# A two-block layer kernel: one broadcast on the GpSimd DMA queue moves ahead of the weight additions

## The chip, the cores and the metric

The kernel runs on one core of a Trainium2 chip. The metric is device time of one execution in microseconds (us); the time before is 983.12 us, the median of 3 runs (982.36 to 985.15). Times inside the kernel are counted from the start of the profiled span.

## The reference

One launch computes two layers in float32 on 512 tokens of width 1024. The first block normalises, projects, pools, runs an attention with forget gates over 8 heads, and projects back. The second block modulates with six vectors that come from a small matrix product, runs two attentions, and ends in a feed-forward part:

```python
mod = c_act @ w_ada[l] + b_ada[l]
sh1, sc1, gt1, sh2, sc2, gt2 = [m[:, None, :] for m in jnp.split(mod, 6, axis=-1)]
...
x = x + gt1 * (mixed @ w_o[l])
h = rmsnorm_2(x, g_norm2[l]) * (1.0 + sc2) + sh2
x = x + gt2 * (jnp.square(jax.nn.relu(h @ w1[l])) @ w2[l])
```

`w1` is 1024 x 4096 and `w2` is 4096 x 1024. Here only `gt2` matters, the gate of the last line, and the product with `w2`.

## The kernel before

Every float32 matrix is split in two parts, an upper and a lower one, and every product is made of three matrix multiplications (L2092 to L2094). Weights come in units of 128 x 2048 floats, 1 MB each, into four places `raw` (three, and `raw3`). For each unit ScalarE writes the upper part `wh` in four chunks (L698), VectorE writes the lower part `wl` in four chunks (L1237), and TensorE multiplies. `wh` and `wl` have two places, so a unit can be split only when the unit two before it has been multiplied.

The feed-forward part starts at about 636 us and runs in quarters q = 0 to 3 over the 4096 hidden channels. A quarter first makes 8 tiles of hidden values from 4 units of `w1` (the function `hidden`), of which ScalarE takes the relu (L1154) and the square (L1170). Quarters 0 to 2 then use 7 products in the manner of Strassen, in the order `PRODUCTS = (1, 2, 7, 6, 5, 3, 4)`, instead of 8 plain ones. Product 6 needs the sum of three blocks of `w2` and products 7, 5 and 4 need sums or differences of two. The blocks are added by transfers: SyncE loads one block to a place (L549), and GpSimd issues a transfer of another block of `w2` that adds to what is there (`add`, L2071, `accum_op=ALU.add`). Each quarter has five such additions, named here by their order:

- add 1: on place a0, the second block of product 7
- add 2: on place a1, the second block of product 6
- add 3: on place a1 again, once add 2 has landed, the third block of product 6
- add 4: on place a2, once product 1 has been split, which used that place; for product 5
- add 5: on place a1, once product 6 has been split; for product 4

ScalarE waits for these transfers just before it splits the unit (L695). SyncE's loads go on a queue of their own and wait for `wl` of earlier units, each time the one whose place they fill.

The gate `gt2` takes another way. VectorE has `mod` ready long before. When ScalarE has squared hidden tile 5 of quarter 0 it writes columns 40 to 47 of `mod` to DRAM in two transfers of 4-byte elements (L1192, semaphore `g1`). GpSimd's function `gate(1)` waits for both (`g1` at 32) and issues one transfer that spreads the row over 128 partitions into `gt[:, 1, :]` (L2002). In the kernel before it is called behind the five additions of quarter 0. Its first reader is VectorE in quarter 3 (L1890). `gate(0)` does the same for `gt1` in an earlier stage, from rows that GpSimd writes itself (L1995). GpSimd works its list in order: while it waits for one semaphore, nothing behind is issued.

Of the kernel before, what the change touches and what calls it, by code (L numbers as in the profile page):

```python
# [88 lines left out]
def pieces_of(heads):  # L89

    out = []
    for n, h in enumerate([*heads, None]):
# [9 lines left out]
        for x in scores:  # L102
# [13 lines left out]
           gate=3, oh_fg=4, ol_fg=5)  # L116
# [13 lines left out]
def program(nc, x, xcols, wall, wf, poolw, params, fng, wada, crow_in, rel, out):  # L130
# [32 lines left out]
    with ExitStack() as ctx:  # L163
# [381 lines left out]
        def _(e):  # L545
# [25 lines left out]
            def twice(p):  # L571

                _, _, *keys = stacks(p)
                for i, k in enumerate(keys):
                    if i < 2:
                        e.wait_ge(a["kh"], 8 + 2 * p + i + 1)
                    else:
                        e.wait_ge(v["kl"], 2 * p + i - 1)
                    par = 64 * (i % 2)
                    e.dma_start(k[64 - par:128 - par, :].bitcast(F32),  # L580
                                k[par:par + 64, :].bitcast(F32)).then_inc(d[f"kd{p % 2}"], 16)
# [104 lines left out]
        def _(e):  # L686
# [127 lines left out]
            def keys(p, src, parts=(0, 1)):  # L814
                _, _, *upper = stacks(p)
                if p == 4:
                    e.wait_ge(v["tile"], 48)
                for i in parts:
                    rows, other = slice(64 * i, 64 * i + 64), slice(64 - 64 * i, 128 - 64 * i)
                    for r in (rows, other) if p < 4 else (rows,):  # L820
                        dst = upper[i][r, :]
                        if p < 4:
                            dst = dst.rearrange("p (a b) -> p a b", a=2)
                        e.activation(dst, src[rows], ACT.Copy).then_inc(a["kh"], 1)
# [21 lines left out]
            def turned(h, j):  # L846
                _, ph, _, _, _ = head(h)
                rows, w_ = (128 if j >= 0 else META), 512 - 128 * max(j, 0)
                bk, _ = turn_bank[n_turn(h, j)]
                e.wait_ge(t["turn"], n_turn(h, j))  # L850
                if h == 8:
                    e.wait_ge(v["xn1"], 4)
                elif h > 0:
                    e.wait_ge(t["value"], n_turn(h - 1, j))
                elif j < 0:
                    e.wait_ge(g["const"], 14)
                e.activation(ph[0:rows, PT[j]:PT[j] + w_], bank[bk][0:rows, 0:w_], ACT.Copy).then_inc(a["turn"], 1)  # L857
# [1083 lines left out]
        def _(e):  # L1941
# [56 lines left out]
            def gate(s_):  # L1998
                e.wait_ge(d[f"g{s_}"], 32)
                if s_ == 0:  # L2000
                    e.wait_ge(v["tile"], 40)
                e.dma_start(gt[:, s_, :], gates[s_:s_ + 1, :].to_broadcast([128, D])).then_inc(d["gt"], 16)  # L2002
# [58 lines left out]
            for i in range(4):  # L2061
                r = sm[:, 144 + i:145 + i]
                e.wait_ge(a["nsq"], 8 + 5 + i)
                e.tensor_scalar(r, sm[:, 136 + i:137 + i], EPS, sm[:, 140 + i:141 + i], ALU.add,
                                ALU.add).then_inc(g["rs3"], 1)
                e.wait_ge(g["rs3"], 2 * i + 1)
                e.tensor_tensor(r, r, half[:, 0:1], ALU.pow).then_inc(g["rs3"], 1)

            def add(q, m, i):

                e.dma_start(raw_at(i), wall[W_MLP + 8 * q + 4 + m], accum_op=ALU.add).then_inc(d[f"wa{i}"], 16)  # L2071


            for q in range(3):
                o, (a0, a1, a2, a3) = W_MLP + 11 * q + 4, places[q]
                e.wait_ge(d[f"w{a0}"], 16 * n_load[o + 2])
                add(q, 2, a0)
                e.wait_ge(d[f"w{a1}"], 16 * n_load[o + 3])
                add(q, 2, a1)
                e.wait_ge(d[f"wa{a1}"], 192 + 16 * n_add[o + 3] - 16)  # L2080
                add(q, 0, a1)
                e.wait_ge(v["wl"], 4 * o + 4)
                add(q, 2, a2)
                e.wait_ge(v["wl"], 4 * (o + 3) + 4)
                add(q, 3, a1)
                if q == 0:
                    gate(1)

        @block.tensor
        def _(e):  # L2090
# [597 lines left out]
```

## Time and profile before

| what | value |
|---|---|
| median of 3 runs | 983.12 us |
| the profiled execution | 983.12 us |
| its span, first to last instruction | 981.3 us |
| TensorE busy | 959.3 us, 98% |
| VectorE busy | 686.3 us, 70% |
| ScalarE busy | 538.6 us, 55% |
| GpSimd busy | 83.2 us, 8% |
| mean granted TensorE clock | 0.998 |

The span is 1.8 us shorter than the time of the same execution. Busy shares are averages over all stages. In the rows, PE is TensorE, PEld its weight load, DVE VectorE, ACT ScalarE, POOL GpSimd and SP SyncE; a q behind the name is that engine's issue of a transfer. L12 is line 12 of the kernel before.

### The profile page before, as it was taken

How to read it: one execution, taken by the hardware profiler on the slowest of the kernel's cores; microseconds unless marked ns; L12 is line 12 of the kernel's file. 1: busy time of each engine (PE TensorE's matmuls, PEld its weight loads, DVE VectorE, ACT ScalarE, POOL GpSimd, SP SyncE). 2: the span in 40 equal slices, each digit the busy share in tenths (PEclk: the TensorE clock that was granted, in tenths of full speed). 3: DMA queues.
4: the chain of work that ended last, by engine and by line, in shares of the span. 5: the costliest groups of instructions: out<-in, count | busy, mean ns of one | idle time of the engine just before them, and what ended most of it. 6: DMA issues, size and time to landing. Idle time of an engine off the chain costs nothing.

```text
span 981.3 us, 13125 instructions
## 1 busy us (share of the span) xinstructions
PE 959.3 (98%) x4712; PEld 800.2 (82%) x4712; DVE 686.3 (70%) x1269; ACT 538.6 (55%) x1053; POOL 83.2 (8%) x173
## 2 busy tenths in 40 slices
PE   8999999999999999999989999999999999999998
PEld 7878998878888888777777887788888888888886
DVE  6487888868788759767668886966644853774773
ACT  6448777753223345489877563446645634644520
POOL 4000001011122012100000000110000001000000
PEclk9999999999999999999999999999999999999999
DMA  8205222238787425644433323446777567473201
GB/s 298 82 24 185 66 76 87 81 145 335 298 318 281 173 108 188 241 92 154 111 119 92 102 65 136 158 112 153 180 221 178 171 201 191 115 224 129 85 33 54
DMA packets 36673, 148.69 MB, mean 152 GB/s; under 512 B 9193, under 2 KB 9193, under 8 KB 24706
## 3 DMA queue, kind: packets, MB, share of 16 engines
q1 hardware_dynamic: 23970, 101.41, 29.6%
q0 software_dynamic: 9568, 42.48, 16.5%
q10 hardware_dynamic: 3072, 3.98, 1.2%
q8 instruction: 38, 0.62, 0.3%
q14 instruction: 25, 0.20, 0.1%
HBM read 138.32 MB, written 5.27 MB: 146 GB/s over the span
## 4 chain that ended last, share of the span: by engine, by line
PE 81%; DVE 9%; ACT 4%; DMA 3%; issue 2%; POOL 0%; SPq 0%; ACTq 0%; DVEq 0%; POOLq 0%
PE psum L2092 24%; PE psum L2094 24%; PE psum L2093 24%; PE psum L2259 3%; PE psum L2238 2%; PE psum L2288 1%; DVE wl L1237 1%; PE psum L2291 1%; DMA raw<-in_wall 1%; DVE two L1776 1%; DMA value_rows<-rows 1%; DVE hl L1277 1%; DVE two L1641 1%; DMA al<-al 1%; DVE xt L1273 1%
## 5 line engine op out<-in xcount | busy, mean ns | idle before, releaser
L2092 PE MATMUL psum<-hh,wh 128*128 128x512 f32 (+1 forms) x720 | 274.2, 381 | 0.7 <-DVE hl L1277 0.6
L2094 PE MATMUL psum<-hh,wl 128*128 128x512 f32 (+1 forms) x720 | 267.4, 371 | 0.0
L2093 PE MATMUL psum<-hl,wh 128*128 128x512 f32 (+1 forms) x720 | 267.4, 371 | 0.0
L1237 DVE TENSOR_TENSOR wl<-raw,wh 128x512 fp32r<-128x512 f32 x328 | 213.8, 683 | 45.6 <-ACT wh L698 45.3
L698 ACT ACTIVATE wh<-raw 128x512 fp32r<-128x512 f32 x328 | 188.8, 620 | 84.1 <-PE psum L2094 68.2
L2092 PEld LDWEIGHTS psum<-hh,wh 128*128 128x128 f32 x720 | 135.4, 188 | 24.3 <-DVE hl L1277 1.5
L2094 PEld LDWEIGHTS psum<-hh,wl 128*128 128x128 f32 x720 | 135.3, 188 | 23.7
L2093 PEld LDWEIGHTS psum<-hl,wh 128*128 128x128 f32 x720 | 135.6, 188 | 21.1 <-issue 1.0
L2092 PE MATMUL psum<-wh,ah 128*128 128x512 f32 x224 | 88.5, 395 | 0.0
L2094 PE MATMUL psum<-wh,al 128*128 128x512 f32 x224 | 87.4, 390 | 0.0
L2093 PE MATMUL psum<-wl,ah 128*128 128x512 f32 x224 | 87.3, 390 | 0.0
L857 ACT ACTIVATE pth<-psum 128x128 fp32r<-128x128 f32 (+4 forms) x104 | 45.9, 442 | 16.4 <-PE psum L2259 15.3
L2259 PE MATMUL psum<-ident,p_sb 128*128 128x128 f32 x272 | 47.2, 276 | 7.2 <-DVE ptl L1449 6.8
L1154 ACT ACTIVATE two<-psum 128x512 f32<-128x512 f32 x32 | 19.1, 598 | 62.2 <-PE psum L2094 62.1
L1449 DVE TENSOR_TENSOR ptl<-psum,pth 128x128 fp32r<-128x128 f32 (+1 forms) x96 | 46.2, 482 | 7.4 <-ACT pth L857 6.8
L2092 PEld LDWEIGHTS psum<-wh,ah 128*128 128x128 f32 x224 | 42.1, 188 | 9.2 <-issue 0.6
L2094 PEld LDWEIGHTS psum<-wh,al 128*128 128x128 f32 x224 | 42.1, 188 | 8.9
L2259 PEld LDWEIGHTS psum<-ident,p_sb 128*128 128x128 f32 x272 | 33.5, 141 | 18.7 <-issue 9.3
L2093 PEld LDWEIGHTS psum<-wl,ah 128*128 128x128 f32 x224 | 42.1, 188 | 8.0
L832 ACT ACTIVATE p_sb<-p_sb,sm 128x528 f32<-128x528 f32 (+3 forms) x64 | 36.0, 563 | 9.5 <-DVE sm L1424 8.1
L838 ACT ACTIVATE p_sb<-p_sb,sm 128x528 f32<-128x528 f32 (+3 forms) x64 | 35.7, 558 | 1.5 <-DVE sm L1429 1.4
L2092 PE MATMUL psum<-wh,hh 128*128 128x512 f32 x76 | 31.6, 416 | 1.2 <-DVE wl L1237 1.2
(335 smaller groups left out, 1632.5 us busy)
## 6 DMA issues: line engine op xcount, KB each, us to landing
raw<-in_wall SPq DMA_DIRECT2D x78, 1024.0 KB, 5.1
raw<-in_wall POOLq DMA_DIRECT2D x15, 1024.0 KB, 7.9
wa<-in_wada POOLq DMA_DIRECT2D x24, 512.0 KB, 6.1
gt<-in_wada POOLq DMA_DIRECT2D x20, 512.0 KB, 6.1
xt<-in_xcols SPq DMA_DIRECT2D x8, 264.0 KB, 8.2
cb<-c_rows SPq DMA_DIRECT2D x8, 264.0 KB, 3.2
x<-in_x SPq DMA_DIRECT2D x4, 512.0 KB, 10.1
x_kept<-x SPq DMA_DIRECT2D x4, 512.0 KB, 2.8
```

The source lines that it names most:

```text
L698: e.activation(home(w)[0][:, 512 * c:512 * c + 512], raw_of(w, c), ACT.Copy).then_inc(a["wh"], 1)
L832: e.activation(block_p(h, i), block_p(h, i), ACT.Exp, bias=nmx, scale=1.0 if h in FG else -1.0, accum_out=su).then_inc(a["exp"], 1)
L838: e.activation(block_p(h, i), block_p(h, i), ACT.Copy, scale=mx).then_inc(a["norm"], 1)
L857: e.activation(ph[0:rows, PT[j]:PT[j] + w_], bank[bk][0:rows, 0:w_], ACT.Copy).then_inc(a["turn"], 1)
L1154: e.activation(two[:, n % 2, :], bank[w1_bank(n)], ACT.Relu).then_inc(a["r"], 1)
L1237: e.tensor_tensor(home(w)[1][:, cs], raw_of(w, c), home(w)[0][:, cs].bitcast(F32), ALU.subtract).then_inc(v["wl"], 1)
L1449: e.tensor_tensor(dst, bank[bk][0:rows, 0:w_], ph[0:rows, o:o + w_].bitcast(F32), ALU.subtract).then_inc(v["turn"], 1)
L2092: e.matmul(out_, lh, rh, start=start, stop=False, skip_group_check=True)
L2093: e.matmul(out_, lh, rl, start=False, stop=False, skip_group_check=True)
L2094: return e.matmul(out_, ll, rh, start=False, stop=stop, skip_group_check=True)
L2238: ins = e.matmul(dst[:, size * j:size * j + size], q[:, 128 * i:128 * i + 128], k[:, size * j:size * j + size], start=k is k_up, stop=k is ...
L2259: ins = e.transpose(bank[bk][:, 128 * (i - i0):128 * (i - i0) + 128], head(h)[0][:, o:o + 128], ident[:, :])
```

## The change

The call `gate(1)` moves from behind the five additions of quarter 0 to ahead of them, and so ahead of the loop over quarters, right behind the loop that makes the four norms on GpSimd. What it waits for and what it transfers stay as they are. Lines of the after version behind the call are one or two lines off those of the kernel before.

```diff
                 e.wait_ge(g["rs3"], 2 * i + 1)
                 e.tensor_tensor(r, r, half[:, 0:1], ALU.pow).then_inc(g["rs3"], 1)
+            gate(1)
 
             def add(q, m, i):
 
...
                 add(q, 2, a2)
                 e.wait_ge(v["wl"], 4 * (o + 3) + 4)
                 add(q, 3, a1)
-                if q == 0:
-                    gate(1)
```

## Rows read from the trace of the kernel before

**Rows 1.** Engines: busy time, share of the span, instructions; then the chain that ended last.

```profile
PE 959.3 (98%) x4712; PEld 800.2 (82%) x4712; DVE 686.3 (70%) x1269; ACT 538.6 (55%) x1053; POOL 83.2 (8%) x173
...
PE 81%; DVE 9%; ACT 4%; DMA 3%; issue 2%; POOL 0%; SPq 0%; ACTq 0%; DVEq 0%; POOLq 0%
```

**Rows 2.** Stretches: length, busy of five engines (instructions), granted clock, DMA share, GB/s.

```profile
646.00:652.00 6.00, 5.82 (x42) 5.46 (x41) 5.36 (x13) 2.31 (x4) 0.00 (x0) 1.00 0.95 175
...
495.00:497.60 2.60, 0.01 (x1) 0.04 (x1) 2.60 (x7) 2.18 (x6) 2.06 (x7) 0.99 0.01 3
497.60:501.00 3.40, 3.40 (x10) 2.82 (x11) 3.40 (x9) 2.98 (x8) 0.27 (x1) 0.50 0.32 72
652.00:975.00 323.00, 323.00 (x1443) 267.74 (x1443) 188.55 (x312) 158.58 (x274) 12.82 (x15) 1.00 0.54 150
```

**Rows 3.** GpSimd's list: start, length, line, count, idle before and its releaser.

```profile
644.54 0.97 POOL L2071 DMA_DIRECT2D raw<-in_wall  x1
658.27 0.88 POOL L2071 DMA_DIRECT2D raw<-in_wall  x1 [12.76 <-DMA raw<-in_wall]
667.21 0.87 POOL L2071 DMA_DIRECT2D raw<-in_wall  x1 [8.07 <-DMA raw<-in_wall]
689.40 0.88 POOL L2071 DMA_DIRECT2D raw<-in_wall  x1 [21.32 <-DVE wl L1237]
703.75 0.87 POOL L2071 DMA_DIRECT2D raw<-in_wall  x1 [13.47 <-DVE wl L1237]
704.29 0.90 POOL L2002 DMA_DIRECT2D gt<-gate_rows  x1
```

**Rows 4.** Line L1192, ScalarE's two writes of the gate rows, with time to landing.

```profile
L1192 ACTq DMA_DIRECT2D gate_rows<-mod x2: 386/836/1286, 678.5 to 678.9; - x2
...
DMA to landing us min/median/max: 9.3/10.0/10.7
```

**Rows 5.** Line L2002, the broadcast: first gate(0) alone, then gate(1).

```profile
L2002 POOL DMA_DIRECT2D gt<-gate_rows x1: 561/561/561, 437.8 to 437.8; - x1
DMA to landing us min/median/max: 5.4/5.4/5.4
...
DMA to landing us min/median/max: 10.3/10.3/10.3
```

**Rows 6.** Line L2071: landing of add 1, of add 3, of add 5, quarter 0.

```profile
DMA to landing us min/median/max: 7.9/7.9/7.9
...
DMA to landing us min/median/max: 9.6/9.6/9.6
...
DMA to landing us min/median/max: 7.8/7.8/7.8
```

**Rows 7.** Line L549, SyncE's loads: one at 695.7, one at 708.8.

```profile
L549 SPq DMA_DIRECT2D raw<-in_wall x1: 328/328/328, 695.7 to 695.7; - x1
...
DMA to landing us min/median/max: 4.8/4.8/4.8
...
L549 SPq DMA_DIRECT2D raw<-in_wall x1: 328/328/328, 708.8 to 708.8; - x1
```

**Rows 8.** ScalarE in order of time: the splits of products 7, 6 and 5.

```profile
695.20 2.19 ACT L698 ACTIVATE wh<-raw 128x512 fp32r<-128x512 f32 x4
...
700.22 2.18 ACT L698 ACTIVATE wh<-raw 128x512 fp32r<-128x512 f32 x4
...
705.66 2.18 ACT L698 ACTIVATE wh<-raw 128x512 fp32r<-128x512 f32 x4
```

**Rows 9.** VectorE in order of time: the split of product 6.

```profile
700.88 2.50 DVE L1237 TENSOR_TENSOR wl<-raw,wh 128x512 fp32r<-128x512 f32 x4 [2.52 <-ACT wh L698]
```

**Rows 10.** TensorE in order of time: first multiplications of products 7, 6 and 5.

```profile
699.53 0.39 PE L2092 MATMUL psum<-wh,ah 128*128 128x512 f32 x1
...
704.97 0.39 PE L2092 MATMUL psum<-wh,s_x 128*128 128x512 f32 x1
...
710.41 0.39 PE L2092 MATMUL psum<-wh,s_x 128*128 128x512 f32 x1
```

**Rows 11.** Tile gt from 600 us on: first reader of the second gate.

```profile
L1890 DVE TENSOR_TENSOR sum_y<-sum_y,gt x8: 683/684/685, 925.5 to 942.8; 128x512 f32<-128x512 f32 x8
```

## The prediction

> **What bounds the kernel now.** I read the page's busy shares first, then the chain that ended last: TensorE is busy for 98% of the span and makes up 81% of the chain, and no other engine carries more than 9% of it [rows 1]. Since an average can hide a stage, I then took the stage of the change. From 652 to 975 us TensorE is busy for 323.00 of 323.00 us at clock 1.00 [rows 2]. So in the feed-forward part the only thing that counts is whether TensorE always has its next operand. Anything that is late by more than its slack adds its lateness to the end, and nothing behind it can give it back, because there is no idle time to eat. Last I read GpSimd's list there, to see when each addition goes out and when its result is needed.
>
> **What moves.** The broadcast of the gate leaves its place behind add 5 (704.29) and comes ahead of add 1 (644.54) [rows 3]. Its own 0.9 us of issue is not the point; its wait is. It needs ScalarE's two writes of the gate rows. They are issued at 678.5 and 678.9 and take up to 10.7 us to land, so the second lands at 678.9 + 10.7 = 689.6 [rows 4]. In the old place this was 14.7 us in the past. In the new one GpSimd stands still from 644.5 to 689.6 us, and behind it in its list stand adds 1 to 4, which went out at 644.54, 658.27, 667.21 and 689.40, and add 5 [rows 3]. ScalarE waits for their landings before it splits products 7, 6 and 5. SyncE's loads have a queue of their own and go out on VectorE's progress, so they keep their times until a split is late. ScalarE's writes of the rows wait for nothing that the additions feed, so the program still ends.
>
> **What the move gives.** The gate lands earlier. Its first reader runs at 925.5 us [rows 11], 211 us after the old landing at 704.29 + 10.3 = 714.6 [rows 5]. The SyncE load at 708.8 loses the broadcast as a neighbour, but TensorE has no idle time that a sooner load could remove [rows 2]. Both are worth 0.
>
> **What it costs, step by step.** The slack first. Product 7 is split from 695.20, product 6 from 700.22, product 5 from 705.66 by ScalarE [rows 8], and TensorE starts them at 699.53, 704.97 and 710.41, 5.44 us apart [rows 10]. From ScalarE's first chunk to the lower part of that chunk it takes 0.66 us (700.22 to 700.88) plus one of four chunks of 2.50 us, 0.7 with its tail [rows 8, 9]; with 0.2 us from a landing to the engine, TensorE can start about 1.55 us after the last addition lands. To cause no delay, add 1 must land by 698.0, add 3 by 703.4 and add 4 by 708.9.
>
> GpSimd issues the broadcast 0.2 us after 689.6, at 689.8. Issues follow one another at 0.54 us (703.75 to 704.29) to 0.9 us (the length of one) [rows 3]: add 1 at 690.4, add 2 at 691.3. Alone, gate(0) landed after 5.4 us [rows 5], so the gate lands at 695.2.
>
> An addition alone lands after 7.9 us [rows 6]. In the 6.00 us from 646 to 652, with only add 1 under way (issued at 644.54), the DMA engines are 0.95 busy [rows 2], so an addition fills all 16 for about 6 us and two don't fit beside one another. The broadcast queued behind add 5 shows the same: add 5 lands at 703.75 + 7.8 = 711.55, the gate 3.0 us later [rows 3, 5, 6]. So I take the transfers as a line: add 1 lands 6.2 us after the gate, at 701.4. A SyncE load issued at 695.7 [rows 7] falls into it; add 3 took 9.6 us where such a load lay beside it against 7.9 alone [rows 6], 1.7 more, so 703.1. Product 7 then starts at 704.65, 5.1 us late.
>
> Add 2 has been in the queue meanwhile: 703.1 + 6.1 = 709.2, and 0.9 us (half of the 1.7) for the SyncE load that goes out at 706.5 once product 7 is split: 710.1. Add 3 may only be issued when add 2 has landed: 710.3, and lands 7.9 us later at 718.2. Product 6 starts at 718.2 + 1.55 = 719.75, which is 14.8 us after 704.97.
>
> Add 4 is in the queue behind add 3: 718.2 + 6.1 = 724.3, so product 5 can't start before 725.85. Add 5 goes out when product 6 is split (about 721.6), lands near 730.5, and is wanted by product 4, three products of 5.44 us after product 6, at 736: it is covered by 4 us or so.
>
> The clock is the last term. The largest wait of TensorE before, from 495 to 497.6 with almost nothing running, was followed by 3.40 us at clock 0.50 [rows 2], that is 1.2 instead of 2.4 GHz, and cost 3.4 x 0.5 = 1.7 us of work. Here TensorE idles 5.1 us before product 7 and some 8 us before product 6. The loss in product 7 lies inside the wait for product 6 and costs nothing. The loss in product 6 counts: its end, and so the start of product 5, is at 719.75 + 5.44 + 1.7 = 726.9, behind the 725.85 of add 4. Against 710.41 that is 16.5 us. It is bounded by 0 and by twice the row, 3.4.
>
> The sum: 981.3 us of span plus 16.5 is 997.8, and with the 1.8 us around the span 999.6 us. The profiled execution took 983.12 us, which is also the median of the runs, so nothing is to be shifted.
>
> Its ends: with no load beside any addition, add 3 lands at 689.8 + 5.4 + 6.2 + 6.1 + 0.2 + 7.9 = 715.6, add 4 at 721.7, product 5 starts at 723.25 without any clock loss: +12.8, 995.9 us. With 1.7 us on each of three additions, add 3 lands at 720.8 and product 5 starts at 720.8 + 1.55 + 5.44 + 3.4 = 731.2: +20.8, 1003.9 us.
>
> On the price of an addition the row says 7.9 us for 1 MB. The Trainium skill, DMA: Bandwidth & Descriptors (section on the anatomy of one DMA issued by GpSimd), fits 2.0 us plus bytes over 436e3 per us, which gives 4.4 us, an estimate from that page. By that price, with 2.4 us of it in the line, add 2 would land at 700.0 and add 3 at 704.6, product 6 would start 1.2 us late, and the kernel would take some 984 us. The trace disagrees: the same transfers as the changed kernel makes take 7.8 to 9.6 us, so this price gets no chance of its own.
>
> **The rivals.** (a) Transfers overlap instead of standing in line. What speaks for it: the loads of SyncE and an addition overlap at 1.7 us instead of adding up. Against: 0.95 busy engines for one addition. If gate and additions cost each other nothing, add 2 lands at 691.3 + 7.9 = 699.2, add 3 at 699.5 + 7.9 = 707.4, product 6 starts at 708.95, 4.0 us late, and with 1.7 us of clock it is +5.7: 988.8 us. The Trainium skill, same page, section Two DMAs through the same engine are not ordered, says that descriptors of one queue start in order but are pipelined; if that reached across whole transfers it would be this case.
>
> (b) The low clock lasts through both products after the second wait instead of 3.4 us: 5.44 lost in each instead of 1.7 in one, +16.5 + 9.2 = +25.7, 1008.8 us. For: the wait is three times as long as the one in the rows. Against: the clock came back there as soon as TensorE had worked 3.4 us.
>
> (c) Not slower: the rows land so early that the additions meet their dates. The additions alone need 0.2 + 0.6 + 0.9 + 7.9 + 0.3 + 7.9 = 17.8 us from the landing of the rows to that of add 3, which must be at 703.4; so the rows must land by 685.6, 6.7 us after their issue, and the queue must overlap as in (a). For: a 1 MB load lands in 4.8 us [rows 7], while these 4 KB take 9.3 and 10.7, so something of that is not bandwidth. Against: nothing in their surroundings changes except that the additions are gone. The price would be 0, 983.1 us; later than 685.6 it costs one for one.
>
> (d) The delay is given back in quarters 1 to 3. Against: TensorE idles nowhere there [rows 2]. It would be 983 to 985 us.
>
> **How the numbers follow.** Forecast 0.80, (a) 0.10, (b) 0.05, (c) 0.02, (d) 0.03. The predicted time is the forecast's, 999.6 us. The range 994 to 1004 us holds the forecast's ends, widened below by 2 us towards (a). Within 0.3% of before (980.2 to 986.1) is what this measurement can't tell from no change; only (c) and (d) lie there, together 0.05, of which I put 0.01 on the faster side and 0.04 on the same; slower has 0.95.
>
> **What would show it.** GpSimd's list: nothing between 644.5 and about 689.6, its wait named after the gate rows, then the broadcast and two issues within 2 us, the third near 710 and the fourth right behind it. TensorE: two waits for ScalarE or VectorE in quarter 0, about 5 us before product 7 and about 8 us before product 6, and clock 0.50 for a few us behind each; then 100% busy as before, every later instruction some 16 us late. If add 2 lands about 8 us after its issue instead of 19, the line of transfers is wrong, (a). If the rows land well before 689, (c). If TensorE shows no wait of over 4 us, the working is wrong at its root.

## The result: 999.0 us after 983.1

| | before | after |
|---|---|---|
| median, us | 983.14 (982.36 to 985.15, 4 runs) | 999.0 (996.34 to 1001.13, 4 runs) |
| ratio to before | | 1.0156, 95% interval 1.0122 to 1.0192 |
| the profiled execution, us | 983.12 | 995.43 |
| its span, us | 981.3 | 993.6 |
| TensorE busy in it, us | 959.3 | 963.2 |

The kernel is 15.9 us slower by the medians. The forecast was 999.6 us, in a range of 994 to 1004.

The list of GpSimd in the profile of the kernel after, in order of time, with start, length, engine, line and what ended the idle time before:

```profile
640.90 0.56 POOL L2067 TENSOR_TENSOR sm<-sm,half 128x1 f32<-128x1 f32 x1
686.70 0.63 POOL L2002 DMA_DIRECT2D gt<-gate_rows  x1 [45.25 <-DMA gate_rows<-mod]
687.33 1.85 POOL L2072 DMA_DIRECT2D raw<-in_wall  x2
705.65 1.74 POOL L2072 DMA_DIRECT2D raw<-in_wall  x2 [16.47 <-DMA raw<-in_wall]
717.18 0.86 POOL L2072 DMA_DIRECT2D raw<-in_wall  x1 [9.79 <-DVE wl L1237]
```

This answers [rows 3]. GpSimd stands still for 45.25 us, and the row names the landing of the gate rows as what ended it. Adds 1 and 2 go out only then, adds 3 and 4 together once add 2 has landed 18 us later, add 5 when product 6 is split. The times from issue to landing in the kernel after, of the two writes of the gate rows, of adds 1 and 2, and of adds 3 and 4:

```profile
L1192 ACTq DMA_DIRECT2D gate_rows<-mod x2: 389/908/1426, 675.4 to 675.8; - x2
DMA to landing us min/median/max: 8.8/9.7/10.6
...
L2072 POOL DMA_DIRECT2D raw<-in_wall x2: 955/1119/1283, 687.3 to 687.9; - x2
DMA to landing us min/median/max: 11.2/14.3/17.4
...
L2072 POOL DMA_DIRECT2D raw<-in_wall x2: 860/1032/1204, 705.6 to 706.2; - x2
DMA to landing us min/median/max: 7.9/10.1/12.3
```

The stretches of the kernel after (length, busy time of TensorE, of its weight load, of VectorE, ScalarE and GpSimd, granted clock, DMA share, GB/s):

```profile
699.00:705.40 6.40, 5.34 (x13) 4.21 (x14) 2.50 (x4) 2.76 (x6) 0.00 (x0) 0.51 1.03 292
713.00:719.20 6.20, 4.09 (x10) 3.25 (x11) 2.50 (x4) 3.78 (x8) 0.86 (x1) 0.50 0.91 176
719.20:987.00 267.80, 267.80 (x1182) 221.41 (x1181) 157.38 (x259) 124.04 (x216) 8.69 (x10) 1.00 0.52 147
```

Against [rows 2] there are now two stretches at clock 0.50, where the kernel before had none in this stage. Behind the second TensorE is again busy for all of 267.80 us: nothing is given back, and nothing more is lost. The waits of TensorE in the kernel after, from 652 us on, and the first multiplications of products 7, 6 and 5 in order of time:

```profile
PE psum L2091 <- issue: 10.1, 2, 6.6
```

```profile
700.06 0.76 PE L2091 MATMUL psum<-wh,ah 128*128 128x512 f32 x1 [3.50 <-issue]
...
715.11 0.77 PE L2091 MATMUL psum<-wh,s_x 128*128 128x512 f32 x1 [6.58 <-issue]
...
722.73 0.39 PE L2091 MATMUL psum<-wh,s_x 128*128 128x512 f32 x1
```

The view calls the cause "issue". In the kernel TensorE waits there for VectorE's lower part, which is two links behind the late transfer. It is the row of ScalarE that names the transfer:

```profile
698.61 2.19 ACT L698 ACTIVATE wh<-raw 128x512 fp32r<-128x512 f32 x4 [6.41 <-DMA raw<-in_wall]
...
713.65 2.19 ACT L698 ACTIVATE wh<-raw 128x512 fp32r<-128x512 f32 x4 [11.89 <-DMA raw<-in_wall]
...
718.58 2.19 ACT L698 ACTIVATE wh<-raw 128x512 fp32r<-128x512 f32 x4 [1.77 <-DMA raw<-in_wall]
```

One thing must be set aside when the two spans are compared: they differ by 12.3 us and the medians by 15.9. In the profiled execution after, the stages ahead went 3.1 us quicker: GpSimd's last norm step starts at 640.90, in the kernel before at 644.02, 0.52 us ahead of add 1. The change touches nothing there, and over the traces of all kernels here this step starts anywhere from 640.4 to 647.7. Part of the 3.1 us is in the attention stage. The TensorE wait near 496 us was 1.9 instead of 3.0 us long, and no low clock came behind it. Here is the same stretch, first before and then after:

```profile
495.00:500.00 5.00, 2.41 (x8) 2.06 (x9) 5.00 (x12) 4.58 (x12) 2.33 (x7) 0.76 0.05 11
```

```profile
495.00:500.00 5.00, 3.99 (x22) 3.44 (x23) 5.00 (x14) 4.48 (x12) 1.29 (x4) 1.00 0.23 52
```

So the price of the change is to be read from the feed-forward stage alone: product 5 starts at 722.73, which is 81.8 us behind the last norm step; before it was 710.41 - 644.02 = 66.4. The difference is 15.4 us, and 12.3 + 3.1 = 15.4 us as well.

### The profile page after: what moved, and what is told of

Same layout as the page of the kernel before. It is cut to its first block, busy times and chain, and to the rows that moved or that the text cites. A ratio compares the mean times of both kernels' runs of the same rounds, so it can differ in the third digit from the quotient of the medians.

```text
span 993.6 us, 13125 instructions
## 1 busy us (share of the span) xinstructions
PE 963.2 (97%) x4712; PEld 802.0 (81%) x4712; DVE 686.3 (69%) x1269; ACT 538.2 (54%) x1053; POOL 83.1 (8%) x173
## 4 chain that ended last, share of the span: by engine, by line
PE 81%; DVE 9%; ACT 4%; issue 3%; DMA 2%; POOL 0%; SPq 0%; ACTq 0%; DVEq 0%; POOLq 0%
PE psum L2091 24%; PE psum L2093 24%; PE psum L2092 24%; PE psum L2258 2%; PE psum L2237 2%; PE psum L2287 1%; PE psum L2290 1%; DVE wl L1237 1%; DVE two L1776 1%; DMA value_rows<-rows 1%; DVE hl L1277 1%; DVE two L1641 1%; DMA raw<-in_wall 1%; ACT wh L698 1%; DVE xt L1273 0%
## 5 line engine op out<-in xcount | busy, mean ns | idle before, releaser
L857 ACT ACTIVATE pth<-psum 128x128 fp32r<-128x128 f32 (+4 forms) x104 | 46.0, 443 | 15.9 <-PE psum L2258 14.9
```

## The experiments

All are compared with the kernel before on the same chip. The table gives what was timed and what the trace shows: the time from the landing of the rows to the landing of add 3 (start of an issue plus its time to landing) and the longest wait of TensorE in quarter 0, ahead of product 6 unless noted.

| kernel | median, us | before beside it | ratio, 95% interval | rows to add 3, us | TensorE's longest wait, us |
|---|---|---|---|---|---|
| e1_wait_only | 999.25 | 984.05 | 1.0155, 1.014 to 1.017 | 24.7 | 10.7 |
| e2_transfer_only | 983.79 | 984.05 | 1.0002, 0.999 to 1.0013 | | none |
| e3_rows_early | 983.79 | 984.05 | 0.9996, 0.9988 to 1.0005 | | none |
| e4_fill | 999.44 | 984.05 | 1.0164, 1.0146 to 1.0181 | 28.2 | 2.2 (product 7) |
| e5_control (the changed kernel) | 999.07 | 982.34 | 1.0171, 1.0144 to 1.0198 | 27.0 | 6.5 |
| e6_fill_fit | 996.53 | 982.34 | 1.0143, 1.0121 to 1.0166 | 27.4 | 1.3 |
| e7_three | 999.77 | 982.34 | 1.0176, 1.0153 to 1.0199 | 29.2 | 8.4 (product 7) |
| p1 | 993.04 | 982.34 | 1.011, 1.0077 to 1.0143 | | 7.3 |
| e8_rows_n4 | 995.86 | 984.34 | 1.0117, 1.0102 to 1.0132 | 28.8 | 11.0 |
| e9_rows_n3 | 992.09 | 984.34 | 1.0079, 1.0059 to 1.0098 | 32.1 | 6.5 |
| p2 | 984.72 | 984.34 | 1.0003, 0.9991 to 1.0014 | | 1.2 |
| p3 | 983.48 | 984.34 | 0.9995, 0.9982 to 1.0007 | | none |

### Is it the wait or the transfer?

My theory was the wait ahead of the additions; the rival, the broadcast itself in the queue. e2_transfer_only puts a broadcast ahead of the additions without a wait for new rows:

```diff
-                    e.wait_ge(d["gt"], 32)
+                    e.wait_ge(d["gt"], 48)
...
+            e.dma_start(gt[:, 1, :], gates[0:1, :].to_broadcast([128, D])).then_inc(d["gt"], 16)
...
                 if q == 0:
+                    e.wait_ge(d["gt"], 32)
                     gate(1)
```

The first two lines are at the gate's first reader in quarter 3, which now counts one broadcast more.

> The kernel before with one more broadcast of the same size and kind, of the first gate's row that has long been in DRAM, ahead of add 1 and with no wait for new rows; the real one stays behind add 5. Theory: add 1 to 3 land some 3 us later than before, which their slack of over 20 us hides: 983 us, unchanged within 1 us. Rival A (the transfer itself is what costs): 995 us or more.

Measured: no difference, as expected. In its trace the broadcast goes out at 644.76, and adds 2 and 3 at 660.19 and 668.61, 1.9 and 1.4 us later than in [rows 3], and TensorE waits for none of it. e1_wait_only has the wait ahead of the additions, and the broadcast stays behind them. Against the kernel before it is one line more; the others are shown for the place:

```diff
+            e.wait_ge(d["g1"], 32)
 
             def add(q, m, i):
...
                 add(q, 3, a1)
                 if q == 0:
                     gate(1)
```

> GpSimd waits for the gate rows ahead of the additions, as in the changed kernel, but the broadcast stays in its old place behind add 5. Theory (the wait holds the additions back, and the broadcast in the queue adds its share): add 1 goes out when the rows have landed and lands some 8 us later, in time or nearly, so the wait before product 7 is under 1 us; add 3 lands about 4 us sooner than in the changed kernel; product 6 starts about 9 us late instead of 13, plus 2 us of low clock: about +11 us, 994 us. Rival A (the broadcast is the cost, the wait is harmless): 983 us. Rival B (the broadcast takes no room in the queue): as the changed kernel, 997 to 1001 us.

Measured: 15.2 us, the whole loss of the result within the intervals. That shows the wait as sufficient. My number of 994 us missed. The trace says why. Add 1 did land sooner, 8.0 us after its issue against 11.2 in the kernel after, and TensorE waited only 1.5 us for product 7. But from the rows to add 3 it took 24.7 us against 27.1 in the kernel after, so the broadcast had been worth 2.4 us in that chain and not 4 (3.8 us at the landing of add 1, which came 8.3 us after the rows here and 12.1 in the kernel after); the rows came 1.8 us later after their issue in this execution (12.4 against 10.6 us); and behind the single long wait of 10.7 us product 6 took 8.3 us instead of 7.6, so the low clock cost 2.9 us instead of 2.2. The list of GpSimd and the first multiplication of product 6 in this kernel:

```profile
693.64 1.89 POOL L2072 DMA_DIRECT2D raw<-in_wall  x2 [47.09 <-DMA gate_rows<-mod]
709.51 1.77 POOL L2072 DMA_DIRECT2D raw<-in_wall  x2 [13.98 <-DMA raw<-in_wall]
```

```profile
719.62 0.77 PE L2093 MATMUL psum<-wh,s_x 128*128 128x512 f32 x1 [10.72 <-issue]
```

Product 6 starts 73.6 us behind the last norm step (at 645.98), against 74.2 in the kernel after (715.11 - 640.90).

### Is it when the rows land?

e3_rows_early, e8_rows_n4 and e9_rows_n3 leave gate(1) where the change put it and move ScalarE's writes of the rows from hidden tile 5 to tile 0, 4 and 3:

```diff
-                if n == 5:
+                if n == 0:
```

> The changed kernel, but ScalarE writes the gate rows after the square of hidden tile 0 of quarter 0 instead of tile 5, some 22 us sooner. Theory: GpSimd is released about 665 us, adds 1 and 2 go out then, add 2 lands near 680, add 3 near 688, all ahead of the dates of products 7 and 6 (698 and 703.4): no wait of TensorE there, 983 us. Rival (the order of the queue, not the landing of the rows, is what costs): 995 us or more.

Measured: the loss is gone.

```profile
666.83 0.63 POOL L2002 DMA_DIRECT2D gt<-gate_rows  x1 [20.88 <-DMA gate_rows<-mod]
667.46 1.85 POOL L2072 DMA_DIRECT2D raw<-in_wall  x2
686.40 0.86 POOL L2072 DMA_DIRECT2D raw<-in_wall  x1 [17.09 <-DMA raw<-in_wall]
```

GpSimd is released at 666.83 and add 3 goes out at 686.40. It lands at 694.4, later than the 688 that I expected but still ahead of its date, and no wait of TensorE follows in the products of quarter 0. So neither the order in the queue nor the transfers cost anything once the rows are there in time.

> The changed kernel with the gate rows written after hidden tile 4 of quarter 0, one tile or 5.44 us sooner than tile 5. Theory (one for one, with 27 us from the rows to the landing of add 3 as in the control): rows at 684.2, add 3 at 711.2, product 6 7.8 us late, product 7 on time, 2 to 2.6 us of low clock: about +10 us, 991 to 994 us. Rival (the cost is a step: it is there whenever the rows come after the old date of add 4): as the control, 999 us.

> The same with the rows written after hidden tile 3, 10.9 us sooner. Theory: rows at 678.7, add 3 at 705.7, product 6 2.3 us late; the low clock may or may not follow so short a wait: +2 to +4.5 us, 984.5 to 987.5 us. Rival (a step): 999 us.

Both miss upward: 11.5 us instead of 10, and 7.8 instead of 2 to 4.5. A step is also excluded, since the loss falls with the date of the rows: 16.7 us in the control, 11.5, 7.8, and none with tile 0. Two things were left out. The landing of the rows scatters: in e8_rows_n4 the second took 12.4 us against 10.8 in the control, 1.6 us more. The larger one in e9_rows_n3, where the rows took only 9.9 us, is the time of add 3 itself beside loads of SyncE. In the trace of e9_rows_n3 GpSimd sends adds 3 and 4 at 696.93, and line L549, SyncE's loads, has two in the window from 695 to 700. Its loads come first, then the additions, as GpSimd issues them and as they land:

```profile
L549 SPq DMA_DIRECT2D raw<-in_wall x2: 327/328/328, 696.1 to 698.8; - x2
...
DMA to landing us min/median/max: 5.5/9.0/12.5
```

```profile
696.93 1.75 POOL L2072 DMA_DIRECT2D raw<-in_wall  x2 [15.82 <-DMA raw<-in_wall]
```

```profile
L2072 POOL DMA_DIRECT2D raw<-in_wall x2: 860/1034/1207, 696.9 to 697.5; - x2
...
DMA to landing us min/median/max: 13.6/15.7/17.9
```

Add 3 took 13.6 us, where it takes 7.9 in the kernel after. In e8_rows_n4 it took 10.3, with a load issued at 701.3 ahead of it. The later the rows, the more of these loads are held back themselves, since each waits for VectorE's split of an earlier unit, and a late product delays that: in the kernel after only one load goes out between 695 and 710, at 701.8, and add 3 has the DMA engines almost to itself. That is a coupling that I did not see. It is read from the traces; no run changes the loads alone. With it the chain from the rows to add 3 gets longer as the rows come sooner: 27.0, 28.8, 32.1 us.

### Which additions matter?

p1, p2 and p3 put gate(1) behind add 1, behind add 2 and behind add 3, and take it away behind add 5. The new place in p1:

```diff
                 add(q, 2, a0)
+                if q == 0:
+                    gate(1)
```

> gate(1) stands behind add 1 and ahead of add 2. Add 1 goes out as before at 644, add 2 at 690 behind the broadcast, add 3 once it has landed. Theory: product 7 is on time, add 2 lands near 702.5, add 3 near 710.5, product 6 starts 7 to 8 us late and loses 2 to 2.6 us to the low clock: about +10 us, 993 to 995 us. Rival (a delayed addition costs its whole delay whichever it is): as the control. Second rival (only the number of transfers between rows and product 7 counts): 983 us.

> gate(1) stands behind adds 1 and 2 and ahead of add 3. Theory: add 3 goes out at 690.4 behind the broadcast and lands near 701.6, add 4 near 708: both just inside their dates of 703.4 and 708.9, so 0 to 1 us, 982 to 985 us. Rival (any addition behind the wait costs about the 15 us): 995 us or more.

> gate(1) stands behind adds 1 to 3 and ahead of add 4. Theory: add 4 goes out about 1 us later than before and lands some 3 us later, near 702, against its date of 708.9: nothing, 982 to 984 us. Rival as for the kernel with gate(1) ahead of add 3.

All three came as expected: 10.7 us for p1, 0.4 for p2, and 0.9 less than before for p3, the last two within their intervals of no change. p1 separates the two dates. Product 7 is on time there, and the only wait of TensorE in quarter 0 is the one ahead of product 6:

```profile
712.01 0.77 PE L2092 MATMUL psum<-wh,s_x 128*128 128x512 f32 x1 [7.31 <-issue]
```

That is 68.4 us behind its last norm step at 643.63, against 61.0 in the kernel before: 7.4 us late, and with the low clock product 6 took 8.4 us instead of 5.44, another 2.9. In p2 add 3 lands 11.6 us after its issue at 694.81, behind the broadcast and with two SyncE loads beside it. Product 6 is only just in time, and 1.2 us of wait comes ahead of product 5. What remains between p1 and the changed kernel is the chain of add 1 ahead of add 2. So what costs is that two additions that must follow one another, and a third ahead of them in the queue, stand behind the wait; with adds 1 and 2 done, nothing is lost.

### Do the transfers stand in line?

e7_three adds two more broadcasts between gate(1) and add 1, into memory that is free then. ScalarE waits for them before it first writes that memory:

```diff
+                if (p, b) == (6, 0):
+                    e.wait_ge(d["gt"], 64)
...
             gate(1)
+            for o_ in (4, 6):
+                e.dma_start(sum_y[:, o_:o_ + 2, :].rearrange("p a b -> p (a b)"),
+                            gates[0:1, :].to_broadcast([128, D])).then_inc(d["gt"], 16)
```

> The changed kernel with two more broadcasts of the same size behind gate(1) and ahead of add 1, into memory that is free at that time. Theory (the transfers of this queue stand in line, each broadcast some 3 us): add 1 and with it add 3 and product 6 come 6 us later than in the control, 1004 to 1006 us. Rival (they overlap and only the wait for the rows counts): as the control within 1 us.

> The changed kernel again, beside the three others on the same chip, as their control: 997 to 1001 us, two waits of TensorE in quarter 0 and clock 0.50 behind each. Nothing is told apart by it alone.

Measured: 0.7 us above the control, not 6; the intervals overlap. By the trace add 1 lands 15.5 us after the rows against 12.0 in the control, so each extra broadcast takes 1.75 us in the line, where I had taken 3 from [rows 5, 6]. The first one is dearer: between e1_wait_only and the kernel after it moved the landing of add 1 by 3.8 us. From there to the landing of add 3 it is then shorter (13.7 us against 15.0), so that the whole chain grows by 2.2 us. The additions do stand in line: add 2 lands 6.9 us after add 1 in the control, as the forecast had it, although the two are issued 0.6 us apart:

```profile
L2072 POOL DMA_DIRECT2D raw<-in_wall x2: 955/1118/1281, 687.1 to 687.7; - x2
...
DMA to landing us min/median/max: 11.1/14.3/17.4
```

This is the control's line of additions: add 1 lands at 687.1 + 11.1 = 698.2, add 2 at 687.7 + 17.4 = 705.1. Why the second half of the chain shortens behind three broadcasts isn't settled. In that trace GpSimd issues add 2 late, at 696.19, with 5.86 us of idle time that no semaphore explains, and SyncE's next load goes out at 706.2 instead of 701.6, away from add 2; which of the two does it was not tried.

### What does the low clock cost?

e4_fill and e6_fill_fit keep TensorE busy in its two waits with multiplications whose results are not used. The edit of e6_fill_fit:

```diff
+                for _ in range({7: 20, 6: 36}.get(p, 0) if q == 0 else 0):
+                    e.matmul(bank[7], hh[:, 0, META:META + 128], hh[:, 0, META:META + 512], start=True, stop=True,
+                             skip_group_check=True)
```

> The changed kernel with TensorE kept busy in its two waits of quarter 0: 14 needless multiplications of 128x512 into a free bank ahead of product 7 and 40 ahead of product 6; nothing else differs, and the additions land when they did. Theory (the low clock behind the second wait costs 2 us and the one behind the first nothing): clock 1.00 throughout, product 6 takes 5.4 instead of 7.4 us, and the kernel is about 2 us faster than the changed one, 995 to 997 us. Rival (the low clock is hidden by add 4, which lands too late anyway): no difference. Second rival (add 4 takes over part): 1 us faster.

> The changed kernel with 20 needless multiplications ahead of product 7 and 36 ahead of product 6, so that they end before the operand of product 6 is there (the 14 and 40 of the earlier run ended too late). Theory (low clock costs product 6 about 2 us): from the split of product 6 to the end of product 6 about 7.5 us against 9.3 in the control, and the median 1 to 2 us below the control's. Rival (add 4 takes the place of the clock): the end of product 6 comes sooner but product 5 waits as long.

e4_fill, with 14 and 40 in place of 20 and 36, missed its forecast and gained nothing. Its 40 ran until 722.4, and product 6 started at 722.27. That is some 0.8 us past the time at which the operand was there (ScalarE's split at 720.06, plus the 1.45 us that lie between split and product 6 in the control), and its additions took 28.2 us instead of 27.0 in that execution. With 20 and 36 the median is 996.53 against 999.07 in the control. The intervals of the two ratios overlap, so the trace has to carry it. The stretch of product 6, in e6_fill_fit and in the control:

```profile
718.20:724.00 5.80, 5.72 (x25) 4.75 (x26) 3.40 (x6) 4.07 (x9) 0.86 (x1) 1.00 0.74 131
```

```profile
714.00:719.00 5.00, 4.19 (x10) 3.35 (x11) 2.59 (x5) 3.28 (x7) 0.86 (x1) 0.50 0.90 165
```

With the filling, product 6 runs from 718.28 to 723.86, 5.6 us, at clock 1.00. In the kernel after it runs from 715.11 to 722.73, 7.6 us, of which the first 4 at 0.50. The low clock behind the second wait costs 2.0 to 2.2 us there. In the other kernels with a long wait product 6 lost from 2.0 us (e8_rows_n4) to 3.0 (e7_three). The low clock behind the first wait costs nothing, because product 7 ends long before product 6 can start. No rival held: product 5 did not wait for add 4 in either.

## Why the prediction was right, and its steps

Times after are those of the profiled execution, whose stage starts 3.1 us sooner; 3.1 is taken off the forecast's dates.

| step | forecast | after |
|---|---|---|
| second gate row lands | 686.5 | 675.8 + 10.6 = 686.4 |
| gate lands | 692.1 | 686.7 + 5.5 = 692.2 |
| add 1 lands | 700.0 | 687.3 + 11.2 = 698.5 |
| product 7 starts | 701.5, 5.1 late | 700.06, 3.6 late |
| add 2 lands | 707.0 | 687.9 + 17.4 = 705.3 |
| add 3 lands | 715.1 | 705.6 + 7.9 = 713.5 |
| product 6 starts | 716.6, 14.8 late | 715.11, 13.2 late |
| low clock in product 6 | 1.7 us | 7.62 - 5.44 = 2.2 us |
| product 5 starts | 723.8, 16.5 late | 722.73, 15.4 late |

The chain came as forecast: the wait for the rows, the additions one behind the other, add 3 chained to add 2, the slack of about 3 us that each split had, the low clock, and no recovery in 260 us of full TensorE. What it had wrong is the SyncE load beside add 1. e1_wait_only, e3_rows_early and p1 to p3 show the wait, its date and the additions behind it as causes, e6_fill_fit the low clock.

Two terms were mis-sized. The larger is add 1 behind the gate: 6.2 us and 1.7 for a SyncE load were taken, and 6.3 were measured. The load that went out at 692.6 did lie beside it, but it was the load that yielded: it took 11.5 us to land. The row I used, an addition of 9.6 us against 7.9 [rows 6], had the load ahead of the addition in time, and here it came behind; that this order decides was not tested. The smaller is the clock, 2.2 for 1.7, in the other direction. The two together make 1.1 us of the 16.5, and they partly cancel, which is luck. So is the landing of the rows: I took 10.7 us from one execution, it was 10.6 here, and over the traces it lies between 9.9 and 13.7. Add 4 landed 5.0 us behind add 3 (forecast 6.1), and was hidden, as forecast.

One argument for the line was weaker than it looked. That an addition alone keeps the DMA engines 0.95 busy [rows 2] doesn't mean that nothing more fits: it moved 175 GB/s, and in the kernel before a SyncE load and add 3 beside one another moved 295 at about the same share:

```profile
667.50:671.00 3.50, 3.50 (x17) 2.92 (x16) 2.02 (x4) 2.91 (x6) 0.58 (x1) 1.00 1.01 295
```

What carries the line is add 2, which landed 6.8 us behind add 1 (6.9 in the control).

The gain was put at 0, and nothing shows one. Before the change TensorE waited for nothing there [rows 2], so a sooner load at 708.8 had no wait to shorten.

Of the rivals, (a), overlap at no cost, fell: add 2 landed 17.4 us after its issue, and not 8; though the broadcasts alone come nearer to it than I thought (e7_three). (b) fell with the 2.2 us, and no kernel here lost more than 3.0. (c) fell because the rows landed at 686.4, which is 689.5 on the dates of the kernel before, and it needed 685.6. Its threshold was too late as well: with the rows written 10.9 us sooner (e9_rows_n3) they landed ahead of 685.6, and the kernel still lost 7.8 us. (d) fell with the row that is busy for 267.80 of 267.80 us. The Trainium skill's price of 2.0 us plus bytes over 436e3 per us for a transfer by GpSimd (DMA: Bandwidth & Descriptors, section on the anatomy of one DMA) gave an estimate of some 984 us. The traces disagree: no addition of 1 MB here landed in under 7.7 us, where the estimate by that price is 4.4.

On the clock the rows show 0.50 behind waits of 3.50 and 6.58 us and 1.00 where TensorE was kept busy through the same time. The Trainium skill, TensorE: Matmul & The Clock Gate, section on the clock gate, says that idle time brings half rate and sustained work brings full rate back, and the trace agrees.

## What to carry to other kernels

- An in-order issuing engine that is only 8% busy can still stop the kernel: before a wait is moved ahead in its list, write down when the awaited thing lands and what is queued behind it, and compare their dates with the first reader's. Here the moved transfer had 211 us of room, and the first result that it passed was wanted 8 us after the awaited rows landed.
- Chained transfers (an addition that needs the landing of another) add their times up behind a wait; a lone one can stay within its slack. Here one addition less behind the wait made 6 us of difference, two less made all of it.
- A wait behind which the clock falls costs more than its length, here 2.0 to 3.0 us more. Where TensorE has to wait again for the next operand anyway, that extra time is hidden, as behind product 7; it was paid behind the last wait.

## What the runs showed of the hardware that I had not expected

- When GpSimd additions and SyncE loads lie beside one another, either can be slowed. A load issued while an addition ran and another stood behind it took 9.2 to 14.3 us instead of 4.8, and 11.5 in the kernel after. An addition issued while a load ran, with nothing of its own queue ahead, took 7.8 to 10.3 us, and 13.6 in e9_rows_n3, where a second load followed. These are readings from the traces; what decides which of the two is slowed was not tested.
- The later of the two writes of gate rows, 4 KB in all, took 9.9 to 13.7 us to land, from one execution to the next. In the kernel before they have landed long before GpSimd asks for them; in the kernel after this scatter is on the path. That may be part of why its runs lie 4.8 us apart (996.34 to 1001.13) against 2.8 before, but eleven runs of the kernel before beside the control lay 5.0 apart, and it was not tested by itself.
- A broadcast of 512 KB has 5.4 us to landing alone. In the queue the first one delayed the landing of the addition behind it by 3.8 us, and each further one by 1.75.
